# The norm moved to VectorE, the first expert's inputs by selection matmuls, and matmuls of constants in TensorE's waits

**Profiler page.** One profiled execution on the slowest core, in us unless ns is written; L12 is line 12 of the kernel. 1 busy time (PEld: TensorE's weight loads), 2 busy tenths in 40 slices (PEclk: granted clock), 3 DMA queues, 4 the chain that ended last, 5 costly groups with the idle time before them and its releaser, 6 DMA issues.

```text
span 1269.9 us, 20365 instructions
## 1 busy us (share of the span) xinstructions
PE 1153.3 (91%) x7843; PEld 1030.0 (81%) x7843; DVE 795.6 (63%) x998; ACT 545.0 (43%) x736; POOL 190.2 (15%) x215
## 2 busy tenths in 40 slices
PE   4999999999999999999998999996089999999970
PEld 3999999999999999999998989985066666666640
DVE  4347467375573764745837644436568888888846
ACT  4434232332322323323233222234157878878742
POOL 0012030030110300303003000002521211211103
PEclk9999999999999999999998999999589999999985
DMA  5242222221221312212221235843559999999946
GB/s 189 67 162 84 69 91 79 96 99 55 94 83 68 103 60 99 83 66 82 83 74 48 73 100 217 283 170 119 221 193 370 381 383 369 390 391 381 347 145 223
DMA packets 50684, 212.36 MB, mean 167 GB/s; under 512 B 7920, under 2 KB 10576, under 8 KB 38128
## 3 DMA queue, kind: packets, MB, share of 16 engines
q1 hardware_dynamic: 36400, 170.98, 37.5%
q0 software_dynamic: 8880, 32.61, 7.2%
q10 hardware_dynamic: 5360, 8.17, 1.8%
HBM read 191.08 MB, written 31.00 MB: 175 GB/s over the span
## 4 chain that ended last, share of the span: by engine, by line
PE 69%; DVE 10%; issue 7%; POOL 6%; DMA 4%; ACT 3%; ACTq 0%; SPq 0%; DVEq 0%; POOLq 0%
PE proj L644 22%; PE proj L1395 13%; PE wideB L1416 7%; PE proj L1039 6%; PE wideA L414 4%; PE proj L972 3%; PE wideB L408 3%; PE small L1039 2%; PE wideA L1378 2%; DMA eraw<-in_w_up 2%; POOL qg L601 1%; PE small L448 1%; DVE wlo L656 1%; POOL decay L603 1%; POOL decay L599 1%
## 5 line engine op out<-in xcount | busy, mean ns | idle before, releaser
L644 PE MATMUL proj<-xnh,whi 128*128 128x288 f32 x1152 | 347.0, 301 | 7.2 <-DVE xnl L2002 7.1
L644 PE MATMUL proj<-xnl,whi 128*128 128x288 f32 x1152 | 346.1, 300 | 0.0
L644 PE MATMUL proj<-xnh,wlo 128*128 128x288 f32 x1152 | 344.7, 299 | 0.0
L644 PEld LDWEIGHTS proj<-xnh,whi 128*128 128x128 f32 x1152 | 217.2, 189 | 8.3 <-issue 6.4
L1490 DVE TENSOR_TENSOR elo<-eraw,ehi 128x2048 fp32r<-128x2048 f32 x96 | 218.7, 2278 | 3.2 <-ACT ehi L1485 3.2
L644 PEld LDWEIGHTS proj<-xnl,whi 128*128 128x128 f32 x1152 | 217.3, 189 | 0.0
L644 PEld LDWEIGHTS proj<-xnh,wlo 128*128 128x128 f32 x1152 | 217.1, 188 | 0.2
L1485 ACT ACTIVATE ehi<-eraw 128x2048 fp32r<-128x2048 f32 x96 | 183.2, 1909 | 1.5 <-DMA eraw<-in_w_up 1.4
L656 DVE TENSOR_TENSOR wlo<-wraw,whi 128x1024 fp32r<-128x1024 f32 x72 | 93.5, 1298 | 43.0 <-ACT whi L652 43.0
L1395 PE MATMUL proj<-ehi,xbh 128*80 128x512 f32 x256 | 103.5, 404 | 1.8 <-DVE xbl L1502 1.8
L652 ACT ACTIVATE whi<-wraw 128x1024 fp32r<-128x1024 f32 x72 | 75.8, 1053 | 67.9 <-PE proj L644 61.6
(11 more groups left out here) (318 smaller groups left out, 2108.3 us busy)
## 6 DMA issues: line engine op xcount, KB each, us to landing
wraw<-in_w_in SPq DMA_DIRECT2D x72, 512.0 KB, 3.3
eraw<-in_w_gate SPq DMA_DIRECT2D x28, 1024.0 KB, 8.7
eraw<-in_w_up SPq DMA_DIRECT2D x28, 1024.0 KB, 16.6
eraw<-in_w_down SPq DMA_DIRECT2D x28, 1024.0 KB, 13.8
wraw<-in_w_out SPq DMA_DIRECT2D x24, 512.0 KB, 4.3
scr_y<-yout SPq DMA_DIRECT2D x32, 320.0 KB, 12.7
grow<-scr_row POOLq DMA_DIRECT2D x8, 640.0 KB, 4.2
scr_gate<-gate ACTq DMA_DIRECT2D x16, 288.0 KB, 2.1
```

Source lines behind the costliest of these rows:

```text
L644: mm = pe.matmul(out, w[:, kc, :], x[:, kc, hh * HALF:(hh + 1) * HALF], start=(j == 0), stop=(j == 23))
```

**Old kernel.**

- time, median of 3 runs: 1272.44 us (1271.56 to 1273.33)
- the profiled execution: 1271.66 us, of it 1269.9 us in the span
- busy over the span: TensorE 91%, VectorE 63%, ScalarE 43%, GpSimd 15%
- 878 to 902 us (routing): TensorE busy 3.96 us, VectorE 19.41, ScalarE 13.43, GpSimd 15.30; clock 0.61
- 902 to 923 us (scatter, first gather): TensorE busy 0.35 us, VectorE 9.60, GpSimd 12.22; clock 0.50
- 923 to 935 us (first expert): TensorE busy 10.19 us; clock 0.66
- 980 to 1100 us (experts): TensorE busy 120.00 us; clock 1.00

**Computes.**

```python
xn = x * rsqrt(mean(x * x, -1) + EPS) * norm2_g           # (576, 1024)
lg = xn @ w_rg + b_rg                                     # 4 groups
gsel = argmax(lg)
pg_sel = softmax(lg)[gsel]
le_sel = (xn @ w_re + b_re).reshape(-1, 4, 8)[gsel]       # 8 experts of that group
top_p, top_i = top_k(softmax(le_sel), 2)
top_p = top_p / sum(top_p)
combine = one_hot(gsel * 8 + top_i) * pg_sel * top_p      # (576, 32)
for e in range(32):
    acc += combine[:, e] * ((silu(xn @ w_gate[e]) * (xn @ w_up[e])) @ w_down[e])
y = rmsnorm(x + acc, final_g)
```

**Patch.** The scaling on ScalarE and the multiplication on GpSimd go; one VectorE operation does both for each unit, two units ahead of the step that waits for the counts and three behind the slots. GpSimd's scatters wait for the unit that they read, and its two memsets come behind them. Expert 0's rows are not gathered any more: VectorE makes a matrix of 128 x 80 for each unit, which has a one where a frame belongs to a slot of expert 0, and TensorE sums, over the five units, the normed rows against it, straight into the turned layout (40 matmuls of f32). Three times TensorE multiplies constants into a bank that nobody reads: 8 times ahead of the counting, 6 times behind it, and twice after the selection. The table of counting numbers gets 80 entries instead of 40, and the step counters are adjusted; both are left out here.

```diff
@@ -270,6 +270,10 @@
         ex = sb(p3, "ex", [P, 6, EXPERTS])
         bt = sb(p3, "bt", [P, 3, OVER, EXPERTS])
         brow = sb(p3, "brow", [P, 3, OVER])
+        p3.close()
+        p3 = area(AT_RAW[2] + EW)
+        rank0 = sb(p3, "rank0", [P, UNITS])
+        pick0 = sb(p3, "pick0", [P, UNITS, BR])
         p3.close()
         p3 = area(AT_TN)
         tn = sb(p3, "tn", [P, UNITS, D])
@@ -795,7 +799,7 @@
         nx = {k: sem("n_" + k) for k in n_names}
         p3_in, route, route_act, route_pe, zero_set, zero_out = (sem(k) for k in
                                                                  ("p3_in", "route", "route_act", "route_pe", "zero_set", "zero_out"))
-        spread_rows = sem("spread_rows")
+        spread_rows, pick_set = sem("spread_rows"), sem("pick_set")
         e_w, e_wd = ([sem(f"e_{n}{r}") for r in range(RING)] for n in ("w", "wd"))
         e_x = [sem("e_x0"), sem("e_x1")]
         e_highs, e_lows = ([sem(f"e_{n}{part}") for part in range(3)] for n in ("high", "low"))
@@ -1213,11 +1217,6 @@
             act.wait_ge(ss_set, KC + 1)
             act.activation(small_sb[:, 8:8 + UNITS], small_sb[:, 0:UNITS], ACT.Sqrt, scale=1.0 / D, bias=epsq[:, 1:2])\
                .then_inc(x_root, UNITS)
-            act.wait_ge(x_recip, 2 * UNITS)
-            act.wait_ge(x2_set, KC)
-            for c in range(UNITS):
-                act.activation(tn[:, c, :], x2[:, c, :], ACT.Copy, scale=small_sb[:, 16 + c:17 + c])\
-                   .then_inc(nx["scaled"], 1)
             act.wait_ge(route, R_GAP)
             act.activation(r4[3][:, :, :], r4[2][:, :, :], ACT.Exp).then_inc(route_act, 1)
             act.activation(r5[:, 9, :], r5[:, 8, :], ACT.Exp).then_inc(route_act, 1)
@@ -1227,12 +1226,18 @@
             weights_high(act, 1, 1, PART_A)
             weights_high(act, 1, 1, PART_B)
 
+        def beside(pe, count):
+
+            for _ in range(count):
+                pe.matmul(proj[2][:, 0:2 * P], ident, const[:, 0:2 * P], start=True, stop=True)
+
         def phase3_tensor(pe):
             pe.wait_ge(route_act, 1)
             for c in range(UNITS):
                 mm = pe.transpose(small[:, LOGITS * c:LOGITS * (c + 1)], lgT[0:LOGITS, U[c]], ident[0:LOGITS, 0:LOGITS])
             mm.then_inc(route_pe, 1)
 
+            beside(pe, 8)
             pe.wait_ge(route, R_PAIRS)
             E = EXPERTS
             pairs = r32[0][:, :, :].rearrange("p u e -> p (u e)")
@@ -1306,12 +1311,25 @@
             link(dve.tensor_tensor(r5[:, 8, :], r5[:, 6, :], r5[:, 4, :], ALU.subtract))
             assert chain[0] == R_GAP, chain
 
+            def normed_unit(c):
+                dve.scalar_tensor_tensor(tn[:, c, :], x2[:, c, :], small_sb[:, 16 + c:17 + c], g2row[:, :],
+                                         ALU.mult, ALU.mult).then_inc(x_scaled, 1)
+
+            dve.wait_ge(x2_set, KC)
+            for c in range(2):
+                normed_unit(c)
+
             dve.wait_ge(route_pe, 2)
             E = EXPERTS
             both = [P, 2, UNITS, E]
             shape = [P, UNITS, E]
             earlier = proj[0][:, 0:UNITS * E].rearrange("p (u e) -> p u e", e=E)
             total = ex[:, 0, :]
+            link(dve.tensor_copy(rank0[:, :], earlier[:, :, 0]))
+            for u in range(UNITS):
+                ins = dve.tensor_scalar(pick0[:, u, :], misc[:, M_IOTA:M_IOTA + BR], rank0[:, u:u + 1], r32[0][:, u, 0:1],
+                                        ALU.is_equal, ALU.mult)
+            ins.then_inc(pick_set, 1)
             link(dve.tensor_reduce(total, proj[1][:, 0:UNITS * E].rearrange("p (u e) -> p e u", e=E), X, ALU.add))
             link(dve.tensor_tensor_scan(ex[:, 2, :], ones[:, 0:E], total, 0.0, ALU.mult, ALU.add))
             link(dve.tensor_tensor(ex[:, 2, :], ex[:, 2, :], total, ALU.subtract))
@@ -1320,6 +1338,8 @@
             link(dve.tensor_reduce(r5[:, 10:12, :], pick[:, :, :, :], X, ALU.add))
             link(dve.tensor_copy(slot_row[:, :].rearrange("p (k u) -> p k u", k=2), r5[:, 10:12, :]))
             assert chain[0] == R_PLACES, chain
+            for c in range(2, UNITS):
+                normed_unit(c)
             place = misc[:, M_PLACE:M_PLACE + 1]
             link(dve.tensor_scalar(ex[:, 4, :], total, place, 4.0 * SLOTS, ALU.is_le, ALU.mult))
             link(dve.scalar_tensor_tensor(ex[:, 4, :], ex[:, 2, :], place, ex[:, 4, :], ALU.add, ALU.add))
@@ -1371,7 +1391,7 @@
 
         def rows_turned(pe, b, k, arrived=None):
 
-            pe.wait_ge(*(arrived or (e_x[k], 8 * (b - k) + 16)))
+            pe.wait_ge(*(arrived or (e_x[k], 8 * (b - k) + 16 * k)))
             wait(pe, e_xl, b)
             v = xb[k][0:BR, :].rearrange("s (p c) -> s c p", c=KC)
             for c in range(KC):
@@ -1440,8 +1460,21 @@
                         step(j)
             return count
 
+        def first_rows(pe):
+
+            beside(pe, 6)
+            pe.wait_ge(pick_set, 1)
+            pe.wait_ge(x_scaled, 2 * UNITS)
+            for c in range(KC):
+                for u in range(UNITS):
+                    v = tn[:, u, :].rearrange("s (p c) -> s c p", c=KC)
+                    mm = pe.matmul(wideA[:, c * P:c * P + BR], v[:, c, :], pick0[:, u, :], start=(u == 0),
+                                   stop=(u == UNITS - 1))
+            mm.then_inc(e_xt, 1)
+
         def phase4_tensor(pe):
-            rows_turned(pe, 0, 0)
+            first_rows(pe)
+            beside(pe, 2)
             for b in range(RING):
                 expert_tensor(pe, b, b, first=(b == 0))
             with pe.Fori(1, EXPERTS // RING - 1) as i:
@@ -1883,22 +1916,17 @@
             pool.wait_ge(ss_set, KC)
             first_experts(3)
 
-            pool.wait_ge(p3_in, 48)
-            for c in range(UNITS):
-                pool.wait_ge(nx["scaled"], c + 1)
-                pool.tensor_tensor(tn[:, c, :], tn[:, c, :], g2row[:, :], ALU.mult).then_inc(x_scaled, 1)
-            pool.wait_ge(x_scaled, 2 * UNITS)
-            for k in range(2):
-                pool.memset(xb[k][:, :], 0.0).then_inc(oT_zero, 1)
-
             pool.wait_ge(route, R_PLACES)
             for c in range(UNITS):
                 rows = frames(c).stop
+                pool.wait_ge(x_scaled, UNITS + c + 1)
                 for k in range(2):
                     pool.indirect_dma_start(
                         scr_rows[0:SLOTS, :],
                         bass.IndirectOffsetOnAxis(slot_row[0:rows, k * UNITS + c:k * UNITS + c + 1], axis=0),
                         tn[0:rows, c, :], None).then_inc(spread_rows, 16)
+            for k in range(2):
+                pool.memset(xb[k][:, :], 0.0).then_inc(oT_zero, 1)
             pool.wait_ge(spread_rows, 16 * 2 * UNITS)
 
             def rows_in(b):
@@ -1912,7 +1940,7 @@
 
             pool.wait_ge(route, R_PLACES + 3)
             pool.wait_ge(oT_zero, 3)
-            for b in range(3):
+            for b in range(1, 3):
                 rows_in(b)
             for b in range(EXPERTS):
                 if b + 3 < EXPERTS:
```

More of the change, by code:

```diff
@@ L65 @@
 DEC_STEPS, DEC_ACTS = 11, 7
-R_PAIRS, R_GAP, R_PLACES, ROUTE_STEPS = 24, 26, 33, 62 + (TOK - 1) // BR
+R_PAIRS, R_GAP, R_PLACES, ROUTE_STEPS = 24, 26, 34, 63 + (TOK - 1) // BR
 C_ID, C_UPPER, C_FIRST, C_ONES, C_BEFORE, C_LEVEL = (P * k for k in range(6))
 C_MISC = C_LEVEL + P * (LEVELS + 1)
-M_VALID, M_ALOG, M_DT, M_RBIAS, M_IOTA, M_PLACE, M_END = 0, 5, 13, 21, 57, 97, 98
+M_VALID, M_ALOG, M_DT, M_RBIAS, M_IOTA, M_PLACE, M_END = 0, 5, 13, 21, 57, 57 + BR, 58 + BR
 CONSTS = C_MISC + M_END
@@ L2100, in spread @@
         return np.broadcast_to(np.asarray(row).reshape(1, -1), (P, np.asarray(row).size))
-    iota = spread(np.arange(40, dtype=np.float32))
+    iota = spread(np.arange(BR, dtype=np.float32))
     consts = np.concatenate([table, valid, spread(a_log[0]), spread(dt_bias[0]),
```

**Predicted.** The bound was when expert 1's rows are turned, behind routing, scatter and gather: 9.4 us removed, 1.3 added ahead of the slots, then selection 12.3, split 1.7, gate-up about 3. Gain 14 to 17 us: 1257 us, between 1254 and 1263.

**Outcome.** Change in run time: -1.1%.

| | before | after |
|---|---|---|
| time, median | 1272.19 us (1271.56 to 1273.33) | 1258.95 us (1257.71 to 1259.54) |
| ratio to before | | 0.9894, 95% interval 0.9877 to 0.9911 |
| the profiled execution, and its span | 1271.66 us, 1269.9 | 1257.71 us, 1255.9 |

The account below looks back on a forecast made before the run.

Parts of the forecast that it names:

- the selection: Expert 0's 40 f32 matmuls: 80 records in 12.3 us, 5 us at the low clock, the rest full, ending at 909.8.
- the eight routing steps: VectorE's steps from 881.41 to 893.07, beside GpSimd's multiplies: about 2.2 us instead of 11.7, so 9.4 us go.
- the slots: Frames' places in the list sorted by expert: to come at 893.2 instead of 901.3.
- ranks and selection matrices: Rank copy and five selections on VectorE, added ahead of the slots: about 1.3 us.
- two norms: Two of VectorE's norms, about 1,430 ns each, were to hide behind TensorE's counting.
- 0.22 us a record: Price of one f32 matmul record on TensorE at the low clock; 0.128 us at the full one.
- the expected 14 to 17 us: Predicted gain at the turn of expert 1's rows, which moves the whole expert stage.
- The turn of expert 1: TensorE's transposition of expert 1's rows: to come at 914.5 to 917 instead of 931.17.
- the case that the prediction had named as its upper bound: All selection matmuls on TensorE at the low clock: the gain is only 8 to 9 us.
- the split: Splitting between expert 0's selection and its gate-up matmuls: 1.7 us.
- 1257: Predicted time of the whole kernel in us, between 1254 and 1263; chance of faster 0.95.
- The strongest other way: VectorE's fifteen steps behind the slots swell 1.9 us each, holding the first split 28 us: about 1284 us; slower had 0.03.

**Why the prediction was right, and which term of it was wrong.**

**The main cause: VectorE's routing steps no longer share the time with GpSimd's multiplies.** The prediction said that the eight routing steps that took 11.7 us would take 2.2 us once GpSimd stopped multiplying beside them. They took 2.18 us. With the five multiplies put back on GpSimd, into a buffer no step waits for, the kernel took 1269.42 us, a ratio of 0.9999 to before: the whole gain was gone, and the slots (the places of the frames in the list sorted by expert) came 9.8 us later. With the norm's move alone, and neither selection nor constants, it took 1260.96 us where the whole change took 1260.63 us and the kernel before 1271.76 us on the same chip. On another chip it took 1262.74 us against 1270.30 before, 7.6 us less. So the move of the norm is the gain. Beside the multiplies only steps with two tensors as inputs swelled (1.5 to 2.6 us), though not each of them; reductions did not (0.17 to 0.43 us). In the kernel before, two neighbours show it (start us, us, engine, line, operation, tiles, count):

```profile
888.29 0.43 DVE L1293 TENSOR_REDUCE r<-r 128x40 f32<-128x160 f32 x1
...
888.98 1.53 DVE L1271 TENSOR_TENSOR r<-r,r 128x40 f32<-128x40 f32 x1
```

The Trainium skill, page "SBUF — State Buffer", section "SBUF: two separate sides", says that the two engines share a pair of ports under an exclusive lock, for which a VectorE operation with two inputs in SBUF contends with a GpSimd one that reads SBUF. The trace agrees: where the multiplies were put back, the longest swelled steps (2.35 to 2.60 us) last about as long as one multiply, 12.12 / 5 = 2.4 us.

**The slots.** The prediction added 1.3 us for ranks and selection matrices and put the slots 21.5 - 9.4 + 1.3 = 13.4 us behind the scaling of the logits (the step that opens the routing, ahead of every changed line). They came at 13.3 us. It hid two norms behind TensorE's counting, and that held: the ranks follow as soon as the counting ends. A norm was put at 1.43 us and took 1.24 us.

**The term that was mis-sized: the selection.** The selection is the set of 40 f32 matmuls, two records each, that sum expert 0's rows out of the normed ones. The prediction gave its 80 records 12.3 us, 5 us at the low clock and the rest at the full one, from f32 matmuls whose weights lie side by side. They took 19.32 us, all at the low clock. The clock alone, the reason that the prediction gave for any delay, does not account for it: with 16 matmuls of constants ahead of it the selection started at the full clock and still took 19.31 us, 0.23 us for each weight load at 2.4 and at 1.2 GHz. What made it so long is the order of reading: the selection takes every eighth f32 of a row as its weights. With neighbouring channels, again behind 16 matmuls of constants, a load took 192 ns instead of 335, the clock stayed full, and the selection took 9.13 us. Whether the other order would have been enough without these constants stays open: at the low clock the prediction's own 0.22 us a record makes 17.6 us of 80 (an estimate), and no run reads neighbouring channels behind the pause of the whole change.

The Trainium skill, page "Advanced Engine Details and Errata", section "SBUF Cachelines", says that an access pattern that changes its 16-byte line at every element pays a penalty; a step of eight f32 is 32 bytes. The trace agrees in direction, with 335 ns against 192; that the line is the cause was not separated from other effects of the step.

**Where the expected 14 to 17 us went.** The turn of expert 1 (TensorE's transposition of its rows, from which every kernel needed 297.0 to 297.9 us to the last expert's last matmuls) was to come 34.7 to 37.2 us behind the scaling of the logits (914.5 to 917, less 879.8). It came at 42.4 us, 5.2 to 7.7 us later, about the 7.0 us by which the selection exceeded its 12.3. So the change won 8.9 us up to there, the case that the prediction had named as its upper bound, with the whole selection at the low clock. The selection thus replaced a path of the same length: expert 0's rows were turned 23.8 us behind the slots by scatter and gather with the norm alone, 23.3 us with the selection, whose matrices delay the slots by 1.4 us. With the short selection the turn came at 36.7 us, where the prediction had put it, and the kernel took 1256.04 us. Even there the path was not quite the predicted one: from the selection to the first matmul of expert 0, put at 1.7 us for the split, 5.1 us passed (906.36 to 911.43), as VectorE was still at its routing steps, and the turn then waited 1.1 us for expert 1's gathered rows.

**Why 1257 was still near.** In part by luck. Of 14.0 us between the two profiled spans, 8.9 lie between the scaling of the logits and the turn of expert 1, and 0.8 between that turn and the start of the last expert's last twelve matmuls. 1.7 us lie ahead of the first changed line, and 2.4 us in those twelve matmuls (5.42 us at the low clock before, 3.00 at the full one after). Neither follows the change: with the norm alone those matmuls took 5.42 us in one run and 2.99 in another, and the scaling of the logits began between 877.33 and 880.66 us in all. On a second chip the gain was 11.1 us (1271.76 to 1260.63). The range held; its middle rested on a selection that was not there.

**The strongest other way** was that steps behind the slots swell beside the ten scatters and cost 28 us. They did not: the small steps there took 0.14 to 0.6 us as before, but for one of 2.15 us beside GpSimd's clearing of the row buffers (0.34 us before).

**The matmuls of constants** changed little. Without all of them the kernel took 1261.13 us; the first twelve matmuls of expert 0 took 5.38 us instead of 3.99, or 2.97 in a second profile of the whole change.

**What to carry to other kernels.**

When VectorE's tiny steps suddenly take 2 us, look at what GpSimd runs in the same microseconds, and move that work to VectorE itself if it fits into a wait or behind the steps that others wait for: here 6.2 us of norms on VectorE replaced 11.7 us of multiplies on GpSimd and shortened the routing by 9.5 us. Before a new path replaces an old one, price it from a row with the same access pattern: a weight load from contiguous columns does not price one that takes every eighth. And a matmul that keeps TensorE busy without a gap does not show that it runs at its pace; as many matmuls with another order of reading, at the full clock, took half as long.

**What the runs showed of the hardware that was not expected.**

Back-to-back work did not bring the full clock. In the whole change the selection kept TensorE occupied without a gap from 895.4 to 914.7 us, and the granted clock was 0.50 (1.2 GHz) all along; it had been 0.99 with the matmuls of constants, and fell at the end of a pause of 4.9 us without a matmul. With 16 constants ahead it began at 1.00 and fell to 0.50 while the selection ran; with neighbouring channels it stayed at 1.00 to the end. The whole change's stretches, TensorE alone (us, busy (x count), granted clock, DMA share, GB/s):

```profile
888.00:891.00 3.00, 2.54 (x12) 0.99 1.02 429
...
895.00:899.00 4.00, 3.60 (x15) 0.50 0.70 288
899.00:903.00 4.00, 4.00 (x18) 0.50 0.91 364
903.00:907.00 4.00, 4.00 (x19) 0.50 0.93 360
907.00:911.00 4.00, 4.00 (x19) 0.50 0.34 99
911.00:914.00 3.00, 3.00 (x14) 0.50 0.17 44
```

The transfers beside it did not set the pace either: four microseconds hold 18 or 19 of its matmuls at 364 GB/s and at 99.

GpSimd seems to be held up in turn: its first two scatters take 1.94 and 2.04 us beside VectorE's last three norms, and the next ones 0.96 us. In the kernel before, with no norm beside them, the ten took 0.90 to 1.38 us. No run moved the norms alone away from the scatters, so the cause is not shown.
